# A PEER block kernel: the lead, the order and the slots of its expert-row gathers

### Which function is being tuned?

```python
D_MODEL = 2048; SEQ = 512; PEER_HEADS = 8; N_KEYS = 128; N_EXPERTS = N_KEYS * N_KEYS; PEER_TOPK = 16
...
h2 = modulate(rms_norm(x, norm2_g[l]), shift2, scale2)
x = x + gate2[:, None, :] * peer_ffn(h2, w_query[l], sub_keys[l], expert_down[l], expert_up[l])
...
# peer_ffn: idx (tokens, 8, 16) from two top-16 lists of keys, gate = softmax of the 16 scores
u = expert_down[ib]
a = jnp.einsum('td,thkd->thk', hb, u).astype(jnp.float32)
act = (jax.nn.gelu(a, approximate=False) * gb).astype(hb.dtype)
vv = expert_up[ib]
return jnp.einsum('thk,thkd->td', act, vv)
```

### What does the change do?

Down rows are fetched two groups ahead in place of three. In the order of GATHERS a single up gather and a single down gather alternate, where four ups and four downs did. The down rows have 8 places (7 homes and 1 slot) in place of 11, the up rows 11 slots in place of 8.

```diff
--- before.py
+++ after.py
@@ -81,17 +81,18 @@
     return n // TOPK * TOPK + n // PER % 4 + n % PER * 4
 
 
-LEAD = 3
+
+LEAD = 2
 GATHERS = [("down", n) for n in range(PER * LEAD)]
-for _g in range(PICK_GROUPS):
-    GATHERS += [("up", PER * _g + n) for n in range(PER)]
-    if _g + LEAD < PICK_GROUPS:
-        GATHERS += [("down", PER * (_g + LEAD) + n) for n in range(PER)]
+for _n in range(PICKS):
+    GATHERS += [("up", _n)]
+    if _n + PER * LEAD < PICKS:
+        GATHERS += [("down", _n + PER * LEAD)]
 
 
 LEFT = [n % RING for n in range(N_TILES - RING, N_TILES)]
 HOMES = 7
-DOWN_RING, UP_RING = HOMES + 4, RING - 4
+DOWN_RING, UP_RING = HOMES + 1, RING - 1
 
 
 FINAL = [(0, 0, BANK), (1, 0, BANK // 2), (1, BANK // 2, BANK)]
@@ -202,8 +203,8 @@
         o += 51 * KB + 512
         slot = [at(f"slot{s}", [P, TILE], o + 8 * KB * s) for s in range(RING)]
         homes = [home_xr, home_mod, home_xn2, home_last, home_h2t, home_keys, home_query]
-        down_row = homes + [slot[s] for s in LEFT[:4]]
-        up_row = [slot[s] for s in LEFT[4:]]
+        down_row = homes + [slot[s] for s in LEFT[:DOWN_RING - HOMES]]
+        up_row = [slot[s] for s in LEFT[DOWN_RING - HOMES:]]
 
         def v(name):
             return vec[:, VCOL[name]]
```

### What did one profiled run look like?

The page is one execution under the profiler, slowest core; times in us unless marked ns, Lnnn a source line. Parts: engine busy times, 40 slices in busy tenths (PEclk is TensorE's granted clock), DMA queues, the critical chain, the costliest instruction groups (busy, mean ns, idle before and its releaser), DMA issues.

```text
span 862.4 us, 5893 instructions; the slowest of 8 cores (850.9 to 862.4 us)
## 1 busy us (share of the span) xinstructions
PE 595.2 (69%) x2352; PEld 189.4 (22%) x2352; DVE 219.4 (25%) x393; ACT 62.2 (7%) x155; POOL 127.2 (15%) x132
## 2 busy tenths in 40 slices
PE   3866677999977666665576666667656665656877
PEld 0211142444411111111121112122111221212222
DVE  1000010020000000000100001046845766577771
ACT  0200020011000000010000001001100101001110
POOL 0000000000000000000000000002334655466621
PEclk9899998888888999999989999999678697879879
DMA  8999999999999999999999999999999999899962
GB/s 264 333 333 337 331 335 337 334 338 337 338 336 338 333 340 337 337 331 339 338 336 333 336 335 331 339 336 337 335 331 314 328 353 337 284 262 319 346 205 85
DMA packets 47419, 276.52 MB, mean 321 GB/s; under 512 B 13298, under 2 KB 13554, under 8 KB 13818
## 3 DMA queue, kind: packets, MB, share of 16 engines
q1 hardware_dynamic: 28960, 207.64, 71.8%
q0 software_dynamic: 18432, 68.51, 23.9%
HBM read 341.32 MB, written 0.52 MB: 396 GB/s over the span
## 4 chain that ended last, share of the span: by engine, by line
DMA 76%; PE 17%; issue 2%; SPq 2%; another core or an unknown queue 1%; DVE 1%; POOL 0%; ACT 0%; POOLq 0%; DVEq 0%
DMA slot<-stream 61%; DMA slot<-up,up_rows 9%; PE bank L363 8%; PE bank L624 5%; PE bank L438 4%; DMA home_last<-down,expert 3%; DMA home_mod<-down,expert 3%; SPq L298 1%; POOL slot L346 0%; DVE products_b L1001 0%; PE h_rows L473 0%; SPq L306 0%; PE h_rows L460 0%; DVE x L1012 0%
## 5 line engine op out<-in xcount | busy, mean ns | idle before, releaser
L363 PE MATMUL bank<-slot,cond_rep 128*64 128x512 f32 x768 | 203.0, 656 | 130.5 <-DMA slot<-stream 130.5
L624 PE MATMUL bank<-slot,diag 128*64 128x512 f32 x512 | 137.8, 700 | 61.0 <-DMA slot<-up,up_rows 61.0
L363 PE MATMUL bank<-slot,h_t 128*64 128x512 f32 x448 | 119.7, 676 | 30.0 <-DMA slot<-stream 28.8
L363 PEld LDWEIGHTS bank<-slot,cond_rep 128*64 128x64 f32 x768 | 50.8, 145 | 275.4 <-DMA slot<-stream 189.2
L334 POOL DMA_INDIRECT home_xr<-down,expert x6 | 6.1, 1014 | 590.2 <-DVE expert L975 588.8
L624 PEld LDWEIGHTS bank<-slot,diag 128*64 128x64 f32 x512 | 45.4, 160 | 153.2 <-issue 148.8
L346 POOL DMA_INDIRECT slot<-up,up_rows x64 | 63.2, 988 | 95.7 <-PE bank L624 48.0
L363 PEld LDWEIGHTS bank<-slot,h_t 128*64 128x64 f32 x448 | 32.3, 149 | 112.1 <-issue 64.1
L797 DVE TENSOR_TENSOR small<-h_rows,vec 128x8 f32<-128x8 f32 x8 | 1.0, 166 | 174.8 <-PE h_rows L382 174.8
L363 PE MATMUL bank<-slot,m_t 128*64 128x512 f32 x128 | 31.0, 605 | 18.7 <-DMA slot<-stream 17.9
L438 PE MATMUL bank<-slot,h_t 128*128 128x512 f32 x64 | 33.9, 701 | 0.8 <-DMA slot<-stream 0.8
(11 more groups left out here) (174 smaller groups left out, 335.8 us busy)
## 6 DMA issues: line engine op xcount, KB each, us to landing
slot<-stream SPq DMA_DIRECT2D x194, 1024.0 KB, 33.8
xr<-x_rows SPq DMA_DIRECT2D x1, 1024.0 KB, 14.6
pool_wt<-pool_w SPq DMA_DIRECT2D x1, 1024.0 KB, 32.7
keys<-keys_t SPq DMA_DIRECT2D x1, 1024.0 KB, 33.5
slot<-up,up_rows POOLq DMA_INDIRECT x64, 20.6
vec<-vec_in SPq DMA_DIRECT2D x1, 488.5 KB, 5.0
slot<-down,expert POOLq DMA_INDIRECT x22, 25.1
out<-x SPq DMA_DIRECT2D x1, 256.0 KB, 2.1
```

The lines of the kernel that those rows point to most:

```text
L363: mm = pe.matmul(bank[b][h * T:(h + 1) * T, :], lhs(cc), w[:, c, h, :], start=(cc == 0 and not opened), stop=(cc == 2 * count - 1))
L624: mm = pe.matmul(bank[g][h * T:(h + 1) * T, :], diag[n // PER % DIAGS][:, n % PER, :], rows[:, h * BANK:(h + 1) * BANK], start=(n == 0), s ...
```

### How fast was the old version?

| what | before |
|---|---|
| median of 3 runs | 855.06 us |
| the profiled execution's own time | 864.25 us |
| its span, slowest core (core 7) | 862.4 us |
| PE, DVE, POOL busy | 69%, 25%, 15% of the span |
| queue q0, the row gathers | 68.51 MB, 128 gathers |
| one gather's issue on POOL | 0.99 us busy, 0.27 us to the next |
| one dot product on DVE (L1001) | 2.29 us |
| weighted sums on PE (L624) | 137.8 us for 64 up rows, 8 matmuls each |
| median from issue to landing | up 20.6 us, down 25.1 us |

### Did it help?

Run time went up by 1.0%.

The changed kernel takes 865.03 us (median of 6 runs, 862.43 to 869.49), the kernel before 856.55 us (median of 6 runs, 854.75 to 859.16). The ratio is 1.0104, interval 1.0082 to 1.0126: slower by 1.0%, where 849 us was forecast. Instructions (5893) and row bytes (68.51 MB on queue q0) are the same as before. The profiled execution took 869.49 us and is the longest of the six.

What follows compares the result with a forecast made beforehand. The prediction took the DMA engines to bound the expert stage. It counted 9 us from a shorter tail and perhaps 2 from filled gaps, took back half for uneven groups, leaving 6 us: 849 us, range 841 to 859.

Steps and rivals of the forecast that it cites:

- What bounds the stage: Expert stage: DMA engines are the bound, 13.0 us for a group of four down and four up gathers at 330 GB/s.
- a lead of two groups leaves 26 us per pair of groups against about 20 needed: Down rows in the expert stage: 10.1 us issue, 4 VectorE and 6 landing fit in 26, so the lead should mostly hold.
- filled gaps: Mid-stage, where the DMA share falls to 0.88 and 0.93: filling these gaps gives perhaps 2 us more.
- The wait on up slots: Expert stage: GpSimd's 48 us wait for TensorE to free one of eight up slots should nearly vanish with eleven.
- The tail: Kernel's end: all but eight ups landed near 830, TensorE ends at 848 in place of 857.3, 9 us gained.
- The way to the other side: Expert stage: landings under load take 20 us and more, VectorE waits at each group, 864 us in all; slower 0.20.

### Why was the prediction wrong?

**The main cause.** The shorter lead of the down rows made the kernel slower. Alone, with order and slots as before, it cost 0.93% (interval 0.56 to 1.31), of the 1.04% of the whole change. The other two parts account for little: the alternating order alone, at a lead of three, gave a ratio of 0.9988 (0.9964 to 1.0013), and order and slots together, on top of the shorter lead, moved the ratio only from 1.0093 to 1.0104, within both intervals. The split of the slots wasn't tried alone. With one group less asked for ahead, DMA engines run out of gathers while VectorE waits for the last engine to finish the row it needs: from 722 to 728 us the changed kernel's DMA share is 0.1 to 0.3, and over the stretch 720 to 740 us it is 0.70, where it was 0.94.

**What bounds the stage: right in kind, wrong in picture.** The prediction named the DMA engines as the bound, from bytes and a rate, at 13.0 us for a group; before, a group took 13.1 us (156.8 us for twelve, mean of the cores). But it took the 16 engines for one queue that is always served evenly. A gather counts as landed when sixteen completions have come. In the kernel before, the first came 6.8 us after the issue and the last 23.6 us after it; the two lay 14.4 us apart (medians of the down rows on core 7), 24.3 us at most. The Trainium skill, "DMA: Bandwidth & Descriptors", section "The descriptor swizzle", says that in a 1 MB transfer to 128 partitions issued from GpSimd each engine writes a fixed set of eight partitions. No run here shows which ones, but a fixed set fits what happened when every partition was given the same number of rows: rows with zero weight are skipped partition by partition, so engines would get unequal work, and with equal rows the kernel before took 839.5 us in place of 853.9. Section "Why a DMA increments its semaphore by 16 and not by 1" of the same page says that only the full sixteen mean that all data has landed; so a dot product waits for the slowest engine, and a deep queue is what lets the others work on.

**The step that failed: "a lead of two groups leaves 26 us per pair of groups against about 20 needed".** Of the 20, 10.1 are issue, 4 are VectorE's, and 6 were put down for the landing of a group's last down row "without a queue". As the landing of a lone gather 6 us is about right: where the last group's first up gather was issued with no other in flight, it landed 5.0 to 5.8 us after its issue (shorter lead alone, cores 0, 2 and 3). What was wrong is that the row that VectorE waits for would find no queue. In the changed kernel 6 to 10 earlier gathers were still in flight when it was issued (groups 4 to 15, cores 0 to 3), and from its issue to its dot product it took 14.3 us (median of all cores). On core 7 it was 15.6 us, 9.7 at the least and 26.3 in the group between the two emptiest stretches. With 10.1 us of issue and 4 of VectorE that is 29.7 us for two groups, above the 26, or 14.9 for one; measured were 14.7 (176.6 us for 12 groups on this core), and 13.5 before. On the mean of the cores the choices of groups 3 to 15 took 166.3 us in place of 156.8.

**What unequal work adds.** Kernels that fetch the same number of rows for every partition (even rows) speak for it as the reason that the short lead loses time in this part: with them the same change of kernel cost 2.2 us there in place of 9.5, and the wait from a group's last issue to its dot product was 12.6 us in place of 14.3. The engines also seldom stop together. From 640 us to the last choice the changed kernel's DMA share stood between 0.05 and 0.70 for 21 to 44 us on each core (6 to 19 us before, 3 to 10 with even rows and a lead of two; half-microsecond slices), and on no core did it fall below 0.05. But the even rows also made the groups equal in size and put the full gathers of a group first, so how much each of these does isn't shown. Nor did even rows take the whole loss away: at a lead of two that kernel took 847.9 us, at a lead of three 839.5, again 1.0% apart, most of it at the place that follows. The 2 us that the prediction hoped for from filled gaps didn't come: the DMA engines' idle time from 640 us to the last choice rose from 15.6 to 35.2 us on core 7.

**A place that wasn't looked at: the end of the stream.** While weight tiles still fill the DMA queues, a gather lands late whatever its size: in the kernel before, the dot product of group 2's last row came 37.8 us after its issue (core 7), and with even rows and a lead of three the last completion of that gather, empty there, came 33.5 us after it (core 1). With a lead of two only eight down rows are out over that time, and when the stream ends nothing is asked for. With the same number of rows for every partition this is the one hole left, 17.95 us without an issue, and from the choice of group 0 to that of group 3 it took 55.6 us in place of 49.3. With the real rows, a lead of two for the first groups only made the kernel slower by 0.87% (0.56 to 1.17); a lead of two for the later groups only, by 1.28% (0.98 to 1.57).

**The wait on up slots: it vanished, and no gain shows.** The 48.0 us that GpSimd stood waiting for TensorE are gone as predicted, but 80.0 us of waiting for the choice of up rows took their place (13.2 before). The slot wait can't have done much harm, as the DMA share before was 0.92 to 1.00 in all but one of the 20 us stretches from 640 to 820 us: while GpSimd stood, enough had been asked for. More up slots at the old lead, the direct trial, wasn't run.

**The tail: right in mechanism, its size three quarters.** From VectorE's last choice to the end of the kernel it took 17.7 us on the slowest core in place of 24.5, and TensorE's backlog of 22.9 us at the end shrank to 6.2. The prediction had 9 us for this, from a start of the tail near 830 us in which the DMA engines had always been fed. The gain of 6.8 us came, and nearly all of it from the lead (5.5 of 6.0 us with the lead alone, mean of the cores), but the last choice came 12.1 us later (850.0 for 837.9). The way to the other side that the prediction named, VectorE waiting at each group for landings under load, near 864 us, was the one that happened, at chance 0.20. That its figure lies so near 865.0 is luck in part: the 20 us and more that it named for a landing would by the prediction's own sum give 34 us for a pair of groups, 4 us lost in each group; the landing took 14.3 us, and 0.8 us a group was lost.

**What stays open.** The two costs, each alone, are 9.9 and 6.3 us by the medians, 16.2 together; a lead of two throughout, with order and slots as before, cost 8.5 (on another chip). The later part's 9.9 holds already the gain at the end (17.9 us after the last choice; 22.4 when the lead is three there), so that doesn't explain it. Nor is it settled why the hole at the stream's end is larger with even rows (6.3 us) than with the real ones (3.7 us with the lead alone, one profiled execution each), nor why the completions of a gather lie 10.6 us apart with even rows and a lead of three, and only 1.6 us with a lead of two (core 1).

### What carries over to other kernels?

A lookahead is to be sized by how long the awaited transfer takes behind what is queued ahead of it, to the last of its completions (here 14.3 us to its use), and not by a lone transfer (5.0 to 5.8 us) or by total bytes over total rate. Where rows are masked partition by partition, allow for engines with unequal work: only queued work keeps the quick ones busy. A wait of the issuing engine for a free buffer costs little while the DMA share stays near 1. Here taking it away gained nothing that shows, and paying for it with lead lost 1%. Look separately at the place where another stream ends, since gathers asked for beside it land late and the lead has to bridge that time too.

### What did the runs show of the hardware?

- The sixteen completions of one indirect gather lay far apart: medians over the down rows of 14.4 to 16.7 us on cores 4 to 7 of the kernel before, up to 24.5 us; 7.0 with the changed kernel on core 1, and 1.6 there with even rows and a lead of two (the 40 of 64 whose records are complete).
- A gather behind a few others took long: from issue to the last completion a 1 MB down gather took 9.3 to 10.8 us (medians of cores 0 to 3 from group 4 on, even rows, lead of two), while a core moved about 320 GB/s, at which 1 MB is 3.3 us. With none in flight a gather took 5.0 to 5.8 us (shorter lead alone, last group's first up row).
- With equal rows for every partition the core's DMA engines stayed at a share of 1.00 for 120 us on end, and the kernel took 14 us less at 8192 rows a core in place of 7968 to 8401; the core that had 224 rows more than before was 8.6 us quicker too.
